# A hybrid decoder layer on eight cores: queries and keys rotated before they are squared, merged heads stored as rows

## The chip, the cores and the metric

The kernel runs on the 8 cores of one Trainium2 chip. Each core computes one half (2048 tokens) of one of four sequences, by the same program and without talking to the others. A core has five engines that run side by side, each through a list of instructions of its own: TensorE (PE, matrix products, its results go to PSUM), VectorE (DVE), ScalarE (ACT), GpSimd (POOL) and SyncE (SP, which here only issues DMAs). They wait for each other by semaphores. The metric is the device time of the slowest core, in microseconds: before the change a median of 1563.85 us over 3 runs (1562.1 to 1567.37).

## The reference, cut to what matters

One layer: a normalised input is projected by `w_in`, a retention branch and an attention branch are computed, gated and added, and an MLP and a gated per-layer embedding follow. The change touches the attention branch and its meeting with the gates:

```python
aq = rmsnorm(aq.reshape(B, S, N_GROUPS, ATT_HEADS, ATT_HD), q_gain[:, None, :])
ak = rmsnorm(ak.reshape(B, S, N_GROUPS, ATT_HEADS, ATT_HD), k_gain[:, None, :])
aq = rotate(aq...); ak = rotate(ak...)
for g, (window, dilation) in enumerate(ATT_PATTERNS):      # (128,1), (512,4), (2048,16)
    o_g, lse_g = dilated_window_attention(aq[:, :, g], ak[:, :, g], av[:, :, g], window, dilation)
wts = softmax(stack(lses), axis=0)
o = einsum('gbsh,gbshd->bshd', wts, stack(outs))
att_branch = o.reshape(B, S, ATT_W) @ w_att_out
gate_r, gate_a = split(sigmoid(gl + b_gate), 2)
x = x + (gate_r * ret_branch + gate_a * att_branch) @ w_o
```

The RMS norm of a head divides by a root of the mean of its squares. That factor is one number for each token and head, so it can be applied after the rotation.

## The kernel before, in words

The program of a core goes through six stages: the state of the retention from the preceding half, the retention of its own 2048 tokens, the attention, the gates with the output projection, the MLP, and the last embedding. The attention has three parts, `GROUPS`: dilation 16 (16 residue classes, each with one preceding and one own block of 128 tokens), dilation 4 (4 classes, one preceding and four own blocks) and dilation 1 (one preceding and 16 own blocks). Keys and values are projected for every block (`zk`, `zv`), queries for own blocks only (`zq`).

A key or query tile of 128 tokens and 4 heads is an item n. It lies in the PSUM bank `pz[n % 2]` and takes these steps, each on one engine: `sq`, ScalarE squares each head and sums it into `ss4`, the squares themselves going to the scratch tile `tB` (L1235); `ab`, VectorE multiplies by the cosines into `tA` (L1422) and, with halves swapped, by the sines into `tB` (L1424); `ln`, ScalarE turns the sums into an inverse root by a logarithm and an exponential (L1242, L1249); `add`, GpSimd adds `tA` and `tB` (L1704); `sc`, VectorE multiplies by the inverse root into `qkf` (L1450; not for keys of dilation 16, whose factor goes into the exponential); `tr`, TensorE transposes the four heads into the bank `pt` (L799); `cp`, a copy to `kst` or `qT` (VectorE L1441, in dilation 1 for keys ScalarE L1255). The next item of the same bank waits on `b_ab`, the end of the rotation. Values are cast by ScalarE from `pz[2]` (`vc`, L1265). The scores `S` of a query block (L995, in dilation 1 after a mask product L990), their exponentials `ex`, masks `mk` and the weighted sum `U` (L1015, L1016) follow two steps later. `ut` adds `U` to what the earlier groups left in HBM; in dilation 1 that is the merge tile `mg` (L1478), `ob` divides by the denominator (L1482, L1486), TensorE transposes `ob` (`ob_tr`), ScalarE copies the result to `oTt` (`ob_cp`, L1260), and SyncE stores it in `scr_o`, already transposed. The gates load four such tiles at a time into `oTg` (L1839), one buffer for all four groups of tokens.

All engines walk through one table `SEQ` of events, sorted by a planned time, and take from it what is theirs. So the planned times of `Att` set the order of the work on every engine, with a step of 6.9 us for an own block and 3.9 us for a preceding one, and the semaphores set when it runs. In the gates, `seq_gates` orders for each of 32 column groups: gate products `gz` and their sigmoids `sg`, the products `rz` and `bz` with `w_ro` and `w_ao`, and VectorE's products. `ROWS` says after which of them SyncE loads rows of x and the next `oTg`.

## Time and profile before

| | before |
|---|---|
| median of 3 runs | 1563.85 us |
| profiled execution | 1561.74 us, its span 1560.6 us |
| spans of the eight cores | 1545.2 to 1560.6 us |
| busy, share of the span | PE 93%, DVE 45%, ACT 40%, POOL 50% |
| attention, about 318 to 772 us | of it PE idle some 7 to 10% in each stage |
| gates | from 772 to 1035 us |

The profile is one execution on the slowest core. A busy share is a mean over stages with different limits. The chain of work that ended last goes mostly through TensorE; what another engine does costs time only where TensorE then waits. In rows of a timeline the columns are start (us), duration (us), engine, line, operation, tile written and tile read; in square brackets stands how long the engine was idle before it and what released it. Records of TensorE overlap by the depth of its pipeline, so a product of eight matmuls reads 1.89 us and takes 1.73.

### The profile page before, as it was taken

The numbers are of one execution on the slowest core, as the hardware profiler recorded it, in microseconds if no ns is written. First come the engines' busy times: TensorE is split into PE (matmuls) and PEld (weight loads), VectorE is DVE, ScalarE is ACT, GpSimd is POOL, SyncE is SP. The second block draws the span as 40 slices with busy tenths as digits, with TensorE's granted clock in tenths as the row PEclk, the third lists the DMA queues.
The fourth block names the chain that finished last, engine by engine and source line by source line (L and its number), as shares of the span: only waits on it lengthen the run. The fifth ranks groups of instructions, "written<-read, shape, count | busy, mean of one in ns | idle before, by whom it ended". The sixth has DMA issues, their size and how long they took to land.

```text
span 1560.6 us, 27486 instructions; the slowest of 8 cores (1545.2 to 1560.6 us)
## 1 busy us (share of the span) xinstructions
PE 1447.4 (93%) x7671; PEld 734.8 (47%) x7824; DVE 696.8 (45%) x1172; ACT 620.2 (40%) x2102; POOL 778.3 (50%) x801
## 2 busy tenths in 40 slices
PE   4979999889899899999889999998999999999998
PEld 2435544356666555555444444443444444444443
DVE  2635666455656777777622333420320410401444
ACT  3833443267667666677612222222013022022322
POOL 3736777557666777866422222245126035045444
PEclk9999999899999999999999999999999999999999
DMA  7994565713422723547682203298330331201544
GB/s 170 223 200 78 99 132 105 114 43 73 87 66 50 157 75 101 113 111 143 114 136 84 73 18 84 54 149 135 54 55 1 55 54 22 34 14 22 123 119 116
DMA packets 177250, 142.65 MB, mean 91 GB/s; under 512 B 97232, under 2 KB 156496, under 8 KB 177104
## 3 DMA queue, kind: packets, MB, share of 16 engines
q1 hardware_dynamic: 131296, 91.96, 23.5%
q0 software_dynamic: 45808, 48.93, 20.9%
q8 instruction: 69, 1.13, 0.3%
q14 instruction: 77, 0.63, 0.1%
HBM read 150.19 MB, written 19.14 MB: 109 GB/s over the span
## 4 chain that ended last, share of the span: by engine, by line
PE 72%; DMA 8%; issue 6%; DVE 5%; ACT 4%; POOL 3%; SPq 1%; DVEq 0%; ACTq 0%; POOLq 0%
PE pz L794 42%; PE ps L794 21%; DMA sb_actT<-sb_rb 2%; PE pt L799 2%; PE po L794 2%; DMA sb_rtb<-rtabs 2%; DVE sb_tB L1424 1%; DMA sb_actT<-sb_xnE 1%; ACT sb_tB L1235 1%; DVE sb_qkf L1450 1%; POOL sb_kf L1617 1%; PE ps L995 1%; DMA sb_oTg<-scr_o 1%; DMA sb_wb<-w_in 1%; ACT sb_rb L1218 1%
## 5 line engine op out<-in xcount | busy, mean ns | idle before, releaser
L794 PE MATMUL pz<-sb_wb,sb_hT_own 128*128 128x512 bf16 x1611 | 384.2, 381 | 4.6 <-DVE sb_rtB L1346 1.2
L1589 POOL TENSOR_TENSOR sb_aT<-sb_rl 128x512 bf16<-128x512 f32 x128 | 133.3, 1045 | 244.0 <-ACT sb_rl L1152 243.9
L794 PEld LDWEIGHTS pz<-sb_wb,sb_hT_own 128*128 128x128 bf16 x1664 | 177.0, 113 | 138.7 <-issue 4.5
L794 PE MATMUL pz<-sb_actT,sb_wu 128*128 128x512 bf16 x1004 | 223.2, 382 | 5.2 <-ACT sb_rl L1152 4.1
L794 PE MATMUL ps<-sb_wdn,sb_aT 128*128 128x512 bf16 x1002 | 222.5, 379 | 3.2 <-DVE sb_x_t L1519 2.0
L1152 ACT ACTIVATE sb_rl<-pz 128x512 f32<-128x512 f32 x128 | 76.4, 597 | 318.1 <-PE pz L794 306.6
L1704 POOL TENSOR_TENSOR sb_tA<-sb_tA,sb_tB 128x512 f32<-128x512 f32 x85 | 127.6, 1502 | 97.9 <-DVE sb_tB L1424 95.7
L1519 DVE TENSOR_TENSOR sb_x_t<-ps,sb_x_t 128x512 f32<-128x512 f32 x64 | 44.1, 691 | 266.2 <-PE ps L794 266.2
L794 PEld LDWEIGHTS pz<-sb_actT,sb_wu 128*128 128x128 bf16 x1024 | 100.7, 98 | 127.1 <-issue 7.9
L794 PEld LDWEIGHTS ps<-sb_wdn,sb_aT 128*128 128x128 bf16 x1024 | 100.1, 98 | 123.1 <-issue 2.5
L1235 ACT ACTIVATE sb_tB<-pz 128x128 f32<-128x128 f32 x468 | 123.0, 281 | 40.3 <-PE pz L794 38.9
L794 PE MATMUL pz<-sb_wb,sb_hT_pre 128*128 128x512 bf16 x446 | 112.8, 392 | 22.6 <-DVE sb_rtB L1346 11.9
L794 PE MATMUL pz<-sb_hT_own,sb_Wg 128*128 128x512 bf16 x486 | 112.5, 382 | 3.7 <-ACT sb_gr L1295 3.3
L1295 ACT ACTIVATE sb_gr<-pz,sb_bgT 128x512 f32<-128x512 f32 x64 | 43.7, 687 | 163.4 <-PE pz L794 163.4
L1422 DVE TENSOR_TENSOR sb_tA<-pz,sb_cg 128x512 f32<-128x512 f32 x117 | 80.2, 686 | 43.0 <-ACT sb_tB L1235 41.1
L1235 ACT ACTIVATION_READ_ACCUMULATOR sb_tB<-pz 128x1 f32 x468 | 99.1, 212 | 0.0
L1496 DVE TENSOR_TENSOR sb_m<-ps,sb_gr 128x512 f32<-128x512 f32 x63 | 43.2, 691 | 111.8 <-PE ps L794 104.9
L794 PEld LDWEIGHTS pz<-sb_wb,sb_hT_pre 128*128 128x128 bf16 x464 | 55.1, 128 | 62.5 <-issue 32.7
L1424 DVE TENSOR_TENSOR sb_tB<-pz,sb_cg 128x512 f32<-128x512 f32 x117 | 79.6, 680 | 0.0
L794 PEld LDWEIGHTS pz<-sb_hT_own,sb_Wg 128*128 128x128 bf16 x496 | 48.8, 98 | 62.4 <-issue 4.8
L799 PE MATMUL pt<-sb_ident,sb_qkf 128*128 128x128 bf16 x468 | 45.1, 218 | 30.7 <-DVE sb_qkf L1450 23.5
L1519 DVE TENSOR_TENSOR sb_x_own_rows<-ps,sb_x_own_rows 128x512 f32<-128x512 f32 x64 | 44.3, 691 | 58.9 <-PE ps L794 58.9
(197 smaller groups left out, 2171.1 us busy)
## 6 DMA issues: line engine op xcount, KB each, us to landing
sb_wb<-w_in POOLq DMA_DIRECT2D x15, 1024.0 KB, 15.3
sb_tab<-atabs SPq DMA_DIRECT2D x69, 128.0 KB, 3.0
scr_att<-sb_ut SPq DMA_DIRECT2D x32, 264.0 KB, 2.0
sb_xt<-x_pre SPq DMA_DIRECT2D x16, 512.0 KB, 8.6
sb_xt<-x_own SPq DMA_DIRECT2D x16, 512.0 KB, 4.6
sb_wu<-w_up POOLq DMA_DIRECT2D x8, 1024.0 KB, 12.5
sb_wdn<-w_down POOLq DMA_DIRECT2D x8, 1024.0 KB, 17.0
y<-sb_ot SPq DMA_DIRECT2D x16, 512.0 KB, 2.9
```

What stands on the lines that cost most here:

```text
L794: ins = pe.matmul(out, l, r, start=(i == 0), stop=(i == n - 1))
L799: ins = pe.transpose(dst[:, off + b * 128:off + (b + 1) * 128], src[:, b * 128:(b + 1) * 128], k.ident[:])
L995: ins = pe.matmul(k.ps[pr][:, c0:c0 + 128], k.kst[(m - 1 + kk) % KR][:, h * 128:(h + 1) * 128], k.qT[i % 3][:, h * 128:(h + 1) * 128], sta ...
L1152: act.activation(out=k.rl1[u % 2][:], in_=k.pz[u % 3][:], func=AF.Relu).then_inc(k.e_rl, 1)
L1235: ins = act.activation(out=k.tB[i % 3][:, hs], in_=k.pz[i % 2][:, hs], func=AF.Square, accum_out=k.ss4[i % 3][:, h:h + 1])
L1295: act.activation(out=k.gr[n % 4][:], in_=k.pz[which][:], func=AF.Sigmoid, bias=k.bgT[:, which * 8 + i % 8:which * 8 + i % 8 + 1]).then_inc ...
L1422: dve.tensor_tensor(out=hv(k.tA[i % 3][:], 4, 128), in0=hv(z, 4, 128), in1=k.cg[i % 4][:, 0:128].unsqueeze(1).to_broadcast([128, 4, 128]), ...
L1424: dve.tensor_tensor(out=k.tB[i % 3][:].rearrange("p (h a f) -> p h a f", h=4, a=2), in0=swap_view(z, 4), in1=halves(k.cg[i % 4][:, 128:256 ...
L1496: dve.tensor_tensor(out=(k.m1, k.m2)[which][:], in0=bank[:], in1=k.gr[n % 4][:], op=ALU.mult).then_inc(k.g_m2, 1)
L1519: dve.tensor_tensor(out=xh, in0=quarters(k.ps[hf][:]), in1=xh, op=ALU.add).then_inc(k.e_x, 1)
L1589: pool.tensor_tensor(out=k.aT[:, j, tg * 512:(tg + 1) * 512], in0=k.rl1[u % 2][:], in1=k.rl1[u % 2][:], op=ALU.mult).then_inc(k.e_aT, 1)
L1704: pool.tensor_tensor(out=out[:], in0=k.tA[i % 3][:], in1=k.tB[i % 3][:], op=ALU.add).then_inc(k.b_add, 1)
```

## The change

Two things change, with their semaphores.

First, an item is rotated as soon as its projection is there: `ab` waits on `b_z` and `sq` waits on `b_ab`. The squares are written back into the bank from which they are read. The next item of the bank waits on `b_sq`. The planned times within an item move: `ab` from 0.7 to 0.1 after the projection, `sq` from 0.1 to 1.4, `ln` from 2.0 to 2.6, `add` from 2.9 to 1.7.

Second, `ob` goes to `scr_o` as it is, tokens on partitions (`ob_st`, planned 7.6 after the scores). The transposes on TensorE, the copy on ScalarE and the tile `oTt` are gone. The gates' loads of `oTg` are DMA transposes. The first group has a buffer of its own, `oTg_t`, and is loaded at step 5 of dilation 1; the second is loaded after column group 1 and no longer after 7.

```diff
-                            ev += [(s - (14.0 if j == 0 else 7.5), "mg_in", j), (s + 4.5, "ob", j), (s + 8.4, "ob_tr", j), (s + 8.8, "ob_cp", j)]
+                            ev += [(s - (14.0 if j == 0 else 7.5), "mg_in", j), (s + 4.5, "ob", j), (s + 7.6, "ob_st", j)]
+                            if j == 5:
+                                ev += [(s + 8.0, "oT_in", 0)]
...
-        return [(e + 0.1, "sq", n), (e - 4.5, "tb", n), (e + 0.7, "ab", n), (e + 2.0, "ln", n), (e + 2.9, "add", n),
+        return [(e + 1.4, "sq", n), (e - 4.5, "tb", n), (e + 0.1, "ab", n), (e + 2.6, "ln", n), (e + 1.7, "add", n),
...
-ROWS = {7: [("own_in", 0)] + [("x_row", t) for t in range(4)], 9: [("x_row", 4)], 11: [("x_row", 5)], 13: [("x_row", 6)],
+ROWS = {1: [("own_in", 0)], 7: [("x_row", t) for t in range(4)], 9: [("x_row", 4)], 11: [("x_row", 5)], 13: [("x_row", 6)],
...
+        self.oTg = [oT_first, oT_a, oT_a, oT_a]
...
             if n >= 2:
-                pe.wait_ge(k.b_ab, n - 1)
+                pe.wait_ge(k.b_sq, n - 1)
...
-        if what == "ob_tr":
-            pe.wait_ge(k.m_ob, i + 1)
-            pe.wait_ge(*pt_copied(k, PT_BEFORE[(what, i)]))
-            transposes(k.pt[:], k.ob[i % 2][:], 4).then_inc(k.m_tr, 1)
...
         if what == "sq":
-            act.wait_ge(k.b_z, i + 1)
+            act.wait_ge(k.b_ab, i + 1)
             if i == 0:
                 act.wait_ge(k.r_qf, NT)
-            if i >= 3:
-                act.wait_ge(k.b_add, i - 2)
             if i >= 3:
                 act.wait_ge(k.b_ln, i - 2)
             for h in range(4):
                 hs = slice(h * 128, (h + 1) * 128)
-                ins = act.activation(out=k.tB[i % 3][:, hs], in_=k.pz[i % 2][:, hs], func=AF.Square,
+                ins = act.activation(out=k.pz[i % 2][:, hs], in_=k.pz[i % 2][:, hs], func=AF.Square,
...
-        if what == "ob_cp":
-            act.wait_ge(k.m_tr, i + 1)
-            if i >= 2:
-                act.wait_ge(k.m_out[i % 2], 16 * (i // 2))
-            act.copy(out=k.oTt[i % 2][:], in_=k.pt[:, 0:512]).then_inc(k.b_cp, 1)
...
-            dve.wait_ge(k.b_sq, i + 1)
+            dve.wait_ge(k.b_z, i + 1)
             dve.wait_ge(k.b_cg, i + 1)
+            if i >= 3:
+                dve.wait_ge(k.b_add, i - 2)
...
     def load_oT(tg):
-        if tg >= 1:
+        if tg == 0:
+            for i in range(2):
+                sp.wait_ge(k.m_out[i], 16 * 2)
+        if tg == 1:
+            sp.wait_ge(k.b_cg, ATT.n)
+        if tg >= 2:
             sp.wait_ge(k.g_bz, 16 * tg)
         for i in range(4):
-            sp.dma_start(out=k.oTg[:, :, i * 128:(i + 1) * 128],
-                         in_=k.scr_o[4 * tg + i].rearrange("p (c t) -> p c t", c=4)).then_inc(k.g_oT, 16)
+            sp.dma_start_transpose(out=k.oTg[tg][:, :, i * 128:(i + 1) * 128], in_=k.scr_o[4 * tg + i]).then_inc(k.g_oT[tg], 16)
...
-        if what == "ob_cp":
-            sp.wait_ge(k.b_cp, ATT.copy_no[("ob_tr", i)])
-            sp.dma_start(out=k.scr_o[i], in_=k.oTt[i % 2][:]).then_inc(k.m_out[i % 2], 16)
-            if i == 13:
-                sp.wait_ge(k.b_cg, ATT.n)
-                load_oT(0)
+        if what == "ob_st":
+            sp.wait_ge(k.m_ob, i + 1)
+            sp.dma_start(out=k.scr_o[i], in_=k.ob[i % 2][:]).then_inc(k.m_out[i % 2], 16)
```

On VectorE, one step of dilation 1, before (`sb_mg` is the merge tile, `sb_ob` the merged heads, `sb_tA` and `sb_tB` the two products of the rotation, `sb_qT` the copy of the transposed query, `sb_qkf` the rescale):

```order
L1478 TENSOR_TENSOR sb_mg_205<-po,sb_mg_205 128x2x129 x2
L1482 RECIPROCAL sb_rl_201<-sb_mg_205 128x4
L1486 TENSOR_TENSOR sb_ob_197<-sb_mg_205,sb_rl_201 128x512
L1441 COPY sb_qT_189<-pt 128x512
L1422 TENSOR_TENSOR sb_tA_169<-pz,sb_cg_163 128x512
L1424 TENSOR_TENSOR sb_tB_172<-pz,sb_cg_163 128x512
L1450 TENSOR_TENSOR sb_qkf_176<-sb_tA_168,sb_rs_1_61 128x512
```

The same step of the changed kernel:

```order
L1470 TENSOR_TENSOR sb_mg_203<-po,sb_mg_203 128x2x129 x2
L1474 RECIPROCAL sb_rl_199<-sb_mg_203 128x4
L1478 TENSOR_TENSOR sb_ob_197<-sb_mg_203,sb_rl_199 128x512
L1414 TENSOR_TENSOR sb_tA_169<-pz,sb_cg_163 128x512
L1416 TENSOR_TENSOR sb_tB_172<-pz,sb_cg_163 128x512
L1433 COPY sb_qT_189<-pt 128x512
L1442 TENSOR_TENSOR sb_qkf_176<-sb_tA_168,sb_rs_1_61 128x512
```

The rotation of the newest query has moved ahead of the copy `sb_qT`. In dilation 4 the copy moves in the same way, behind `ut` and the rotation. In dilation 16 the copy moves behind the rotation of the own key, and the copy of the first key of a residue behind the rotation of the other one.

On ScalarE, one step of dilation 1, before (`sb_E` are the exponentials, `sb_ss` the sums of squares, `sb_vaug` the values):

```order
L1275 ACTIVATE sb_E_192<-ps 128x512 x2
L1235 ACTIVATE sb_tB_170,sb_ss_0_54<-pz 128x128 x4
L1260 COPY sb_oTt_199<-pt 128x512
L1255 COPY sb_kst_185<-pt 128x512
L1265 CAST sb_vaug_180<-pz 128x4x128
L1242 ACTIVATE sb_ln_0_57<-sb_ss_0_54,sb_epsc 128x4
L1249 ACTIVATE sb_rs_0_60<-sb_ln_0_57 128x4
L1235 ACTIVATE sb_tB_171,sb_ss_1_55<-pz 128x128 x4
L1242 ACTIVATE sb_ln_1_58<-sb_ss_1_55,sb_epsc 128x4
L1249 ACTIVATE sb_rs_1_61<-sb_ln_1_58 128x4
```

The same step of the changed kernel:

```order
L1266 ACTIVATE sb_E_192<-ps 128x512 x2
L1238 ACTIVATE sb_ln_2_59<-sb_ss_2_56,sb_epsc 128x4
L1245 ACTIVATE sb_rs_2_62<-sb_ln_2_59 128x4
L1251 COPY sb_kst_185<-pt 128x512
L1231 ACTIVATE pz,sb_ss_0_54<-pz 128x128 x4
L1256 CAST sb_vaug_180<-pz 128x4x128
L1238 ACTIVATE sb_ln_0_57<-sb_ss_0_54,sb_epsc 128x4
L1245 ACTIVATE sb_rs_0_60<-sb_ln_0_57 128x4
L1231 ACTIVATE pz,sb_ss_1_55<-pz 128x128 x4
```

The copy to `sb_oTt` is gone, the squares write to `pz`, and the logarithm of the query stands behind the exponentials. In dilation 16 the order of ScalarE is the same before and after.

On SyncE, step 5 of dilation 1 of the changed kernel (`sb_tab` is a table of cosines and sines, `scr_o` the merged heads in HBM):

```order
L1937 DMA sb_mg_203<-scr_att 128x528
L1940 DMA scr_o<-sb_ob_197 128x512
L1836 DMA_TRANSPOSE sb_oTg_t<-scr_o 128x4x128 x4
L1912 DMA sb_tab_160<-atabs 128x256
L1937 DMA sb_mg_200<-scr_att 128x528
```

Before, four plain loads of `sb_oTg` stood behind the fourteenth store.

## Rows read from the trace of the kernel before

**Rows 1.** The page, the chain that ended last, shares of the span by engine.
```profile
PE 72%; DMA 8%; issue 6%; DVE 5%; ACT 4%; POOL 3%; SPq 1%; DVEq 0%; ACTq 0%; POOLq 0%
```

**Rows 2.** Waits of TensorE, 330 to 508 us: waiter <- releaser, total us, times, longest.
```profile
PE pt L799 <- DVE sb_qkf L1450: 12.7, 14, 0.9
```

**Rows 3.** Waits of TensorE, 508 to 640 us.
```profile
PE pt L799 <- DVE sb_qkf L1450: 10.1, 17, 0.9
```

**Rows 4.** Waits of TensorE, 640 to 772 us.
```profile
PE pt L799 <- ACT sb_oTt L1260: 6.7, 13, 0.8
```

**Rows 5.** Timeline of one residue of dilation 16.
```profile
423.12 0.41 DVE L1441 COPY sb_kst<-pt 128x512 bf16<-128x512 bf16 x1
...
424.05 0.22 ACT L1235 ACTIVATION_READ_ACCUMULATOR sb_tB<-pz 128x1 f32 x1
...
424.44 0.69 DVE L1422 TENSOR_TENSOR sb_tA<-pz,sb_cg 128x512 f32<-128x512 f32 x1 [0.91 <-ACT sb_tB L1235]
424.81 0.21 ACT L1249 ACTIVATE sb_rs<-sb_ln 128x4 f32<-128x4 f32 x1
425.05 0.68 DVE L1424 TENSOR_TENSOR sb_tB<-pz,sb_cg 128x512 f32<-128x512 f32 x1
...
426.33 0.59 ACT L1265 CAST sb_vaug<-pz 128x512 bf16<-128x512 f32 x1
...
429.06 0.38 PE L799 MATMUL pt<-sb_ident,sb_qkf 128*128 128x128 bf16 x4 [0.91 <-DVE sb_qkf L1450]
```

**Rows 6.** The chain in order of time, 700 to 760 us: start, us, what.
```profile
704.03 1.14 ACT sb_tB L1235 x8
```

**Rows 7.** Timeline of one step of dilation 4.
```profile
560.44 0.22 PE L1015 MATMUL po<-sb_vaug,sb_E 128*128 128x129 bf16 x1
...
563.49 0.61 PE L995 MATMUL ps<-sb_qT,sb_kst 128*128 128x128 bf16 x8
...
567.61 0.22 PE L1015 MATMUL po<-sb_vaug,sb_E 128*128 128x129 bf16 x1
```

**Rows 8.** Timeline, entry of the gates.
```profile
783.89 0.22 PE L1015 MATMUL po<-sb_vaug,sb_E 128*128 128x129 bf16 x1
...
784.39 0.76 DVE L1478 TENSOR_TENSOR sb_mg<-po,sb_mg 128x258 f32<-128x258 f32 x2 [10.29 <-PE po L1016]
...
788.42 1.86 PE L794 MATMUL ps<-sb_oTg,sb_wao_t 128*128 128x512 bf16 x4 [3.91 <-DMA sb_oTg<-scr_o]
...
793.53 3.62 PE L794 MATMUL pz<-sb_hT_own,sb_Wg 128*128 128x512 bf16 x15
```

**Rows 9.** Timeline of dilation 1, and the times of all `ob`.
```profile
706.13 0.22 PE L1015 MATMUL po<-sb_vaug,sb_E 128*128 128x129 bf16 x1
706.81 1.67 PE L794 MATMUL pz<-sb_wb,sb_hT_own 128*128 128x512 bf16 x7
710.27 0.38 PE L990 MATMUL ps<-sb_am,sb_ident 128*128 128x512 bf16 x1
714.09 0.22 PE L1015 MATMUL po<-sb_vaug,sb_E 128*128 128x129 bf16 x1
715.13 0.75 DVE L1478 TENSOR_TENSOR sb_mg<-po,sb_mg 128x258 f32<-128x258 f32 x2
716.33 1.23 DVE L1486 TENSOR_TENSOR sb_ob<-sb_mg,sb_rl 128x512 bf16<-128x512 f32 x1 [0.17 <-DVE sb_rl L1482]
...
L1486 DVE TENSOR_TENSOR sb_ob<-sb_mg,sb_rl x16: 691/1232/1416, 661.0 to 785.6; 128x512 bf16<-128x512 f32 x16
```

**Rows 10.** SyncE's issues and TensorE at the third token group; a transposing issue.
```profile
891.91 2.81 SPq L1839 DMA_DIRECT2D sb_oTg<-scr_o  x4
...
900.81 1.03 PE L794 MATMUL ps<-sb_oTg,sb_wao 128*128 128x512 bf16 x4
...
L1891 SPq DMA_TRANSPOSE sb_qkT<-sb_qf x14: 1188/1190/1819, 117.1 to 276.6; - x14
```

**Rows 11.** The page, DMA issues: out<-in, count, us to landing.
```profile
sb_qkT<-sb_qf SPq DMA_TRANSPOSE x14, 2.4
```

More of the change, by code:

```diff
@@ L218, in __init__ @@
         self.n = n
-        uses = [w for w in in_time(ev) if w[0] in ("tr", "ob_tr")]
+        uses = [w for w in in_time(ev) if w[0] == "tr"]
         self.copy_no = {w: i + 1 for i, w in enumerate(uses)}
@@ L306, in pt_users @@
 def pt_users():
-    uses = [w for w in SEQ if w[0] in ("x_tr", "rb_tr", "qk_tr", "tr", "ob_tr")]
+    uses = [w for w in SEQ if w[0] in ("x_tr", "rb_tr", "qk_tr", "tr")]
     return dict(zip(uses[1:], uses[:-1]))
@@ L504, in tiles @@
         self.ob = ring("ob", [128, 512], BF16, 2)
-        self.oTt = ring("oTt", [128, 512], BF16, 2)
         self.rl = ring("rl", [128, 4], F32, 2)
@@ L514, in tiles @@
         self.mg = [mg0, mg1]
+        oT_first = tile("oTg_t", [128, 4, 512], BF16)
         self.at = free_at
@@ L519, in tiles @@
         self.wro = tile("wro", [128, 8, 1024], BF16)
-        self.oTg = tile("oTg", [128, 4, 512], BF16)
+        oT_a = tile("oTg", [128, 4, 512], BF16)
         self.gr = ring("gr", [128, 512], F32, 3)
@@ L674, in sems @@
         self.w_o_s = s("w_o")
-        self.g_oT = s("g_oT")
+        self.g_oT = [s("g_oT%d" % i) for i in range(4)]
         self.g_gz = s("g_gz")
@@ L1029, in pe_program @@
                         pe.wait_ge(k.w_g, 64)
-                        pe.wait_ge(k.b_ab, ATT.n)
+                        pe.wait_ge(k.b_sq, ATT.n)
                     for c in range(6):
@@ L1069, in pe_program @@
             if i % 8 == 0:
-                pe.wait_ge(k.g_oT, 64 * (tg + 1))
+                pe.wait_ge(k.g_oT[tg], 64)
             if i >= 1:
                 pe.wait_ge(k.g_m2, 2 * i)
-            group(k.ps[1][:], [(wao[:, c, c0:c0 + 128], k.oTg[:, c, :]) for c in range(4)]).then_inc(k.g_bz, 1)
+            group(k.ps[1][:], [(wao[:, c, c0:c0 + 128], k.oTg[tg][:, c, :]) for c in range(4)]).then_inc(k.g_bz, 1)
         if what == "d":
@@ L1299, in act_program @@
             if i == 0:
-                act.wait_ge(k.m_ob, NT)
-                act.wait_ge(k.m_out[0], 16 * 8)
-                act.wait_ge(k.m_out[1], 16 * 8)
+                act.wait_ge(k.b_cp, ATT.n)
+                act.wait_ge(k.b_ut, 6 * NT)
             act.wait_ge(k.d_new, 2 * i + 2)
@@ L1484, in dve_program @@
             if i >= 2:
-                dve.wait_ge(k.m_tr, i - 1)
+                dve.wait_ge(k.m_out[i % 2], 16 * (i // 2))
             dve.tensor_tensor(out=hv(k.ob[i % 2][:], 4, 128), in0=u[:, :, 0:128],
@@ L1835, in load_oT @@
     def load_oT(tg):
[L1836 removed]
+        if tg == 0:
[4 more added lines that the diff above has]
+        if tg >= 2:
             sp.wait_ge(k.g_bz, 16 * tg)
         for i in range(4):
[L1839 to L1840 removed]
+            sp.dma_start_transpose(out=k.oTg[tg][:, :, i * 128:(i + 1) * 128], in_=k.scr_o[4 * tg + i]).then_inc(k.g_oT[tg], 16)
     def load_x(t):
+        if t == 0:
+            sp.wait_ge(k.g_bz, 16)
         if t in (8, 9):
@@ L1949, in sp_program @@
             sp.wait_ge(k.m_ob, NT)
+            load_oT(1)
             sp.dma_start(out=k.gmlp_b[:], in_=bcast_rows(k.g_mlp, D)).then_inc(k.c_gnorm, 16)
-            load_oT(1)
         if what == "oT_in":
```

1 line of the change is left out of this document (removed).

## The prediction, made before the changed kernel ran

> **What bounds the kernel now.** I read the page's chain first: 72% of the span lies on TensorE [rows 1], and nothing else has a tenth of it. So a gain must come out of TensorE's own idle time or out of its work. The waits of TensorE, stage by stage, come next [rows 2 to 4]. In the dilation-16 stage (330 to 508 us) its transposes wait 14 times, 12.7 us together, 0.91 us each, for the rescaled query or key tile `qkf`. In the dilation-4 stage (508 to 640) it is 17 times, 10.1 us. In the dilation-1 stage (640 to 772) that wait is nearly gone and another stands there, 13 times and 6.7 us, for ScalarE's copy `oTt` of the transposed merged heads. At the entry of the gates TensorE waits 3.91 us for the load of `oTg` [rows 8]. That is 33 us that the change can reach, of 1560.6.
>
> **Dilation 16, the rotation first.** The timeline of one residue [rows 5] shows what holds the rescale up. VectorE copies a key at 423.12 (0.41), is idle 0.91 us until ScalarE's squares of the query are done, and rotates from 424.44: two products of 0.69 and 0.68, starts 0.61 apart, 1.29 together. Then it must rotate another key before it rescales the query, and TensorE's transpose waits for that until 429.06. Without the wait for the squares the rotation runs from 423.45 to 424.74. ScalarE's four squares (1.14 us, [rows 6]) follow about 0.17 later, the gap between the end of the squares now (424.05 + 0.22) and 424.44: 424.91 to 426.05. The logarithm and exponential end 0.75 after the squares (425.02 now), so at 426.8. The next rotation is long done. The rescale can stand at 427.0 to 427.7, and the transpose, which TensorE would reach at 429.06 - 0.91 = 428.15, no longer waits.
>
> What is late next is ScalarE. Its order of work in this stage is unchanged, but the first squares end at 426.05 and not at 424.27, so the following squares run from 427.0 to 428.15 and the cast of the values, today at 426.33, from 428.06 to 428.66. The projection of the own values needs that bank and would start at 428.39. It starts near 428.7: 0.3 to 0.35 us of new wait. Around the loop the last squares of a residue come 0.05 to 0.1 us late for the exponentials too. I take 0.91 - 0.35 - 0.06 = 0.5 us for each of the 14: 7.0 us. The bounds: all of it (12.7 us), or a loss of 0.1 each (-1.4 us) if rotating and squaring by turns costs 0.3 us more at each of its three handovers.
>
> No row shows ScalarE writing to PSUM. The nearest is the same square with its output in SBUF, 1.14 for four [rows 6]; I take the same, between 0.8 and 1.5. The Trainium skill (ScalarE: Activation LUTs, Step-by-step: what each stage is for) says that "ScE→PSUM is faster than ScE→SBUF"; by that rule the cast is less late and this stage gains more than my 7.0. No row here shows by how much. The output tile was scratch before and is scratch now, so its new place costs nothing else; a bank is free for the projection after rotation and squares, as before, in the other order.
>
> **Dilation 4.** Here the table moves VectorE's copy of the transposed query (`qT`) behind the next rotation, and the scores S need that copy. From the first matmul of U at 560.44 [rows 7]: VectorE sees the first half after 0.5 (783.89 to 784.39, [rows 8]), adds for 0.76, rotates for 1.29, copies for 0.42, and TensorE starts some 0.3 later; with 0.08 of overlap at each joint the scores start at 563.5. Now they start at 563.49 in the record and could come 0.6 earlier without the wait. So the wait moves from the transpose to the scores; I take 0.1 us a step, 16 steps, 1.6 us. Bounds: 10.1 us (all), or -0.25 a step, -4 us, if the addition starts 0.75 after U.
>
> **Dilation 1, merged heads as rows.** The four transposes of `ob` (0.22 us) and the wait of 0.50 behind them leave TensorE's order; ScalarE loses a copy of 0.6. From S to U TensorE now takes 710.27 to 714.09, 3.82 us [rows 9]; 3.10 is left. From U to S it takes 4.14 (706.13 to 710.27), and there VectorE comes in again, because `qT` now stands behind the rotation: merge at 0.5, `ob` 1.20 later (715.13 to 716.33), `ob` for 0.69 to 1.23, and the query's projection, which runs from 706.81, is seen no sooner than 2.55 after U. With the short `ob` the rotation starts at 2.6, the copy at 3.8, the scores at 4.5; with the long one at 4.8. The long `ob` is the usual one now, with an addition of GpSimd beside it; that addition falls earlier in the new order, so I take the short one: 3.10 + 4.5 = 7.6 against 7.96, 0.36 us for each of 14 steps, 5.0 us. Bounds: 10.1 us (0.72 a step) and -0.34 a step, -4.8 us, with the longest `ob` (1.42) and slow handovers.
>
> **Entry of the gates.** The first load of `oTg` is issued now behind 14 stores, amid weight loads. In the new kernel it stands at step 5 of that stage, in a buffer of its own, some 60 us ahead: its 3.91 us go. Behind it TensorE ran at the lower of its levels: four matmuls took 1.86 us at 788.42, against 1.03 at 900.81 [rows 8, 10]. New: U ends at 784.35, the first product with `wao_t` at 785.2, the eight with `wro_t` at 786.9, and the next waits for VectorE, which has merge, `ob` and two products to do from 784.39, until about 787.6. The third gate product starts at 788.5 and not at 793.53: 5.0 us. Bounds 2.5 to 6.5.
>
> **SyncE.** A transposing issue takes 1.19 us (up to 1.82), and lands in 2.4 [rows 10, 11]; a plain one takes some 0.6. Four are 4.8 us. Only the third token group is tight: its loads are issued at 891.91 and read at 900.81, 8.9 us later; 4 x 1.19 + 2.4 = 7.2, with the longest issues 9.7. I take nothing. The source here is HBM, and no row shows a transpose from there. The Trainium skill (DMA: Bandwidth & Descriptors, Latency and other measured facts) puts an HBM access at 0.2 us on average and 2 us under high load; by it the sum would be 9.2 us and the wait 0.3. In the merge stage four such issues hold back a table load that is three steps ahead. Cost: none.
>
> **Sum.** 7.0 + 1.6 + 5.0 + 5.0 = 18.6 us. The profiled execution took 1561.74 us (span 1560.6), so 1543.1; the median of three runs is 2.1 higher, so 1545.
>
> **The rivals.**
> A, the full gain: order and handovers cost nothing, 12.7 + 10.1 + 10.1 + 5.0 = 37.9 us, 1526. For it: every wait in [rows 2 to 4] is one that the change takes away or moves. Against it: the cast behind the squares and the copies behind the rotation, whose starts are worked out above.
> B, rotating and squaring by turns eats the gain of dilation 16: 11.6 us are left, 1552. For it: the cast would stand 2.3 us later in the residue than now (426.33 to 428.66), and all of ScalarE's later work behind it.
> C, slower: VectorE's queue. `qT` waits behind a rotation which waits for a projection and, in the last stage, for `ob`. If that makes the scores 0.3 us a step later than now in 30 steps (-4.8 and -4.8), with dilation 16 at -1.4 and the gates at +5, the time is 1570. It decides from scores more than 4.86 us after U in the last stage.
> D, the transposes from HBM land late: 3 to 6 us in the third token group, with the rest as forecast, 1550.
> E, the change does not do what it says: another wait holds the same step in all three stages and TensorE's period stays; only small change is left, 1562.
>
> **How the numbers follow.** Forecast 0.50 (its own range 1538 to 1551), A 0.12, B 0.17, C 0.08, D 0.06, E 0.07. Times of one kernel can be told apart from about 0.3%, 4.7 us: faster is under 1559.2. A, B, D and the forecast lie there, less a little of B: 0.84. Same takes E and the rest of B, 0.09; slower is C, 0.07. The range to hold 8 in 10 goes from near A to past B: 1531 to 1557.
>
> **What would show it.** Right: in dilation 16 no wait for `qkf` and a short one of the value projection for the cast; in dilation 4 a wait of the scores for `qT` and a period of 7.0 to 7.2; in dilation 1 a period near 7.6 with the scores waiting for `qT`; no wait for the `oTg` load, first matmuls of the gates at full clock. Wrong: waits for `qkf` still there, a cast later than 428.7 in its place in the residue, a wait for the load at the third token group, or a squares quartet that is far from 1.14 us.

## The result, and the profile after

The changed kernel takes 1560.01 us (median of 8 runs), the kernel before 1567.69 us beside it (8 runs). The ratio is 0.9956, with a 95% interval of 0.9936 to 0.9975: some 7 us faster, between 4 and 10. The forecast was 18.6 us less than before and a time between 1531 and 1557. So the direction is right and the size is not. (The forecast started from a median of 1563.85 us before, and beside the changed kernel the same kernel took 3.8 us more; the difference of the two is the fairer measure.) (In a few executions of either kernel the cores of a die run slower; the ratios leave these out.)

The page's chain of the changed kernel, shares of the span by engine, to be held against [rows 1]:

```profile
PE 63%; DVE 10%; issue 8%; DMA 7%; ACT 7%; POOL 3%; SPq 1%; DVEq 1%; ACTq 0%; POOLq 0%
```

TensorE's share of the chain fell from 72% to 63%, VectorE's doubled from 5% to 10% and ScalarE's went from 4% to 7%: more steps now end on these two. Whose work it is can be read in the waits of TensorE, on core 0, the slowest: first dilation 16 (330 to 508 us), then dilation 4 (508 to 640), dilation 1 (640 to 772) and the gates with what follows (772 to 1070). Columns: what waited, what released it, total us, times, longest.

```profile
PE pt L801 <- DVE sb_qkf L1442: 10.1, 14, 0.7
PE pt L801 <- DVE sb_kst L1433: 4.5, 1, 4.5
...
PE pt L801 <- DVE sb_qkf L1442: 9.5, 11, 1.4
...
PE ps L992 <- DVE sb_qT L1433: 4.9, 13, 1.0
...
PE pz L796 <- ACT sb_gr L1286: 3.3, 1, 3.3
PE pz L796 <- POOL sb_mT_a L1746: 2.7, 1, 2.7
```

Against [rows 2 to 4] and [rows 8]: the wait for `oTt` is gone, that for the load of `oTg` is gone, but the wait for `qkf`, 12.7 and 10.1 us before, is still there with 10.1 and 9.5 us, and 4.5 us stand once for `sb_kst` at the start of the attention, where the kernel before waits 2.8.

How long each stage lasts, in us, as the median of the eight cores, from the first and last instruction of a tile in the trace of each kernel. "Start" runs from the last `sb_rP` of the retention to the first copy into `sb_ut`; the three dilations run to their last write of `sb_ut` or `sb_mg`; "gates" runs from there to the first product with `sb_wu`.

| kernel | start | dilation 16 | dilation 4 | dilation 1 | gates |
|---|---|---|---|---|---|
| before | 28.7 | 171.4 | 132.7 | 134.4 | 245.5 |
| changed | 30.5 | 169.9 | 135.1 | 128.3 | 244.8 |
| changed, minus before | +1.8 | -1.5 | +2.4 | -6.1 | -0.7 |
| forecast | 0 | -7.0 | -1.6 | -5.0 | -5.0 |

Four terms of the sum missed: dilation 16 by 5.5 us, dilation 4 by 4.0, the gates by 4.3, the start by 1.8. Dilation 1 did 1.1 better. The stages of the table add up to 4.1 us of the 7. They don't cover the stages before, where the cores differ by 10 us from one another in both kernels, and they come from one execution each; the slowest cores of these two executions took 1561.74 and 1558.13 us, 3.6 apart.

The timeline of a residue of dilation 16 in the changed kernel, core 0, shows what happened to the rescale:

```profile
435.11 0.68 DVE L1416 TENSOR_TENSOR sb_tB<-pz,sb_cg 128x512 f32<-128x512 f32 x1
435.78 0.42 DVE L1433 COPY sb_kst<-pt 128x512 bf16<-128x512 bf16 x1
436.01 1.27 POOL L1696 TENSOR_TENSOR sb_qkf<-sb_tA,sb_tB 128x512 bf16<-128x512 f32 x1
436.20 1.64 DVE L1442 TENSOR_TENSOR sb_qkf<-sb_tA,sb_rs 128x512 bf16<-128x512 f32 x1
437.08 0.56 ACT L1256 CAST sb_vaug<-pz 128x512 bf16<-128x512 f32 x1
437.25 1.17 POOL L1683 TENSOR_TENSOR sb_cg<-sb_tab,sb_qgs 128x256 f32<-128x256 f32 x1
437.76 0.68 DVE L1414 TENSOR_TENSOR sb_tA<-pz,sb_cg 128x512 f32<-128x512 f32 x1
438.08 0.38 PE L801 MATMUL pt<-sb_ident,sb_qkf 128*128 128x128 bf16 x4 [0.73 <-DVE sb_qkf L1442]
```

The rescale (L1442) takes 1.64 us. GpSimd's `add` started 0.19 us ahead of it and ran to 437.28. The rescale's end, 437.84, is 0.56 us after that. Over its 85 instructions it is so as a rule; the second row of this pair is GpSimd's add in the same kernel (min, median and max in ns):

```profile
L1442 DVE TENSOR_TENSOR sb_qkf<-sb_tA,sb_rs x85: 673/1627/2211, 343.2 to 772.3; 128x512 bf16<-128x512 f32 x85
L1696 POOL TENSOR_TENSOR sb_qkf<-sb_tA,sb_tB x32: 1257/1272/1283, 328.1 to 506.5; 128x512 bf16<-128x512 f32 x32
```

In the kernel before, core 6, a residue has the same two instructions the other way round:

```profile
427.52 0.68 DVE L1424 TENSOR_TENSOR sb_tB<-pz,sb_cg 128x512 f32<-128x512 f32 x1
428.12 0.68 DVE L1450 TENSOR_TENSOR sb_qkf<-sb_tA,sb_rs 128x512 bf16<-128x512 f32 x1
428.41 1.53 POOL L1704 TENSOR_TENSOR sb_qkf<-sb_tA,sb_tB 128x512 bf16<-128x512 f32 x1 [1.26 <-DVE sb_tB L1424]
```

There the rescale stands directly behind the rotation on VectorE's own queue, starts first and takes 0.68; GpSimd's add comes second and takes 1.53 instead of 1.27. The new table puts a copy of 0.42 us between rotation and rescale. That is enough for GpSimd to be first. VectorE spends 118.9 us on rescales now (85 of 1399 ns on the page) against 59.7 before (85 of 702 ns). The order of the starts decides: in the changed kernel, core 0, 67 rescales begin with an instruction of GpSimd already under way (median 1.70 us) and 17 begin ahead of the one beside them (0.69, none longer).

The rule is in the Trainium skill (SBUF — State Buffer, Who interferes with whom): a VectorE instruction with two inputs in SBUF contends with a GpSimd instruction that reads SBUF, and whichever starts first holds what they share for its whole length. The trace agrees, within the 0.12 us by which the rescale's 0.56 behind the add fall short of its 0.68: the rescale reads `tA` and `rs` from SBUF and is held up; the rotation at 437.76, which reads PSUM and one SBUF tile, takes its 0.68 us with GpSimd's product of 437.25 to 438.42 beside it. The page bore on this change and the prediction did not use it.

### The profile page after: what moved, and what is told of

It reads as the page before. It is cut to its first block, busy times and chain, and to the rows that moved or that the text cites. A ratio compares the mean times of both kernels' runs of the same rounds, so it can differ in the third digit from the quotient of the medians.

```text
span 1557.1 us, 27281 instructions; the slowest of 8 cores (1542.9 to 1557.1 us)
## 1 busy us (share of the span) xinstructions
PE 1444.4 (93%) x7607; PEld 730.5 (47%) x7760; DVE 750.7 (48%) x1172; ACT 614.9 (39%) x2086; POOL 785.4 (50%) x801
## 4 chain that ended last, share of the span: by engine, by line
PE 63%; DVE 10%; issue 8%; DMA 7%; ACT 7%; POOL 3%; SPq 1%; DVEq 1%; ACTq 0%; POOLq 0%
PE pz L796 36%; PE ps L796 21%; ACT pz L1231 3%; DMA sb_actT<-sb_rb 3%; DMA sb_rtb<-rtabs 2%; DVE sb_qkf L1442 2%; DVE sb_tB L1416 2%; PE po L796 2%; ACT sb_E L1274 2%; DVE sb_tA L1414 1%; DMA sb_actT<-sb_xnE 1%; POOL sb_kf L1609 1%; PE pt L801 1%; DMA sb_wb<-w_in 1%; PE ps L997 1%
## 5 line engine op out<-in xcount | busy, mean ns | idle before, releaser
L1231 ACT ACTIVATE pz<-pz 128x128 f32<-128x128 f32 x468 | 124.0, 265 | 117.0 <-DVE sb_tB L1416 116.6
L1696 POOL TENSOR_TENSOR sb_tA<-sb_tA,sb_tB 128x512 f32<-128x512 f32 x85 | 116.8, 1374 | 83.3 <-DVE sb_tB L1416 83.3
L1442 DVE TENSOR_TENSOR sb_qkf<-sb_tA,sb_rs 128x512 bf16<-128x512 f32 x85 | 118.9, 1399 | 3.7 <-ACT sb_rs L1245 2.6
L1231 ACT ACTIVATION_READ_ACCUMULATOR pz<-pz 128x1 f32 x468 | 87.5, 187 | 0.1
## 6 DMA issues: line engine op xcount, KB each, us to landing
sb_tab<-atabs SPq DMA_DIRECT2D x69, 128.0 KB, 3.4
```

The costliest lines, as they stand in the source:

```text
L1231: ins = act.activation(out=k.pz[i % 2][:, hs], in_=k.pz[i % 2][:, hs], func=AF.Square, accum_out=k.ss4[i % 3][:, h:h + 1])
L1442: dve.tensor_tensor(out=hv(k.qkf[i % 4][:], 4, 128), in0=hv(k.tA[i % 3][:], 4, 128), in1=k.rs4[i % 3][:].unsqueeze(2).to_broadcast([128, 4 ...
L1696: pool.tensor_tensor(out=out[:], in0=k.tA[i % 3][:], in1=k.tB[i % 3][:], op=ALU.add).then_inc(k.b_add, 1)
```

## The experiments

Two questions stood at the start. Is the stretched rescale (theory A) what ate the gain of the two wide stages, or does the new order of rotation and squares itself set a bound (theory B)? And which of the two edits brought the 7 us?

**VectorE's old order.** One number of the table.

```diff
-        return [(e + 1.4, "sq", n), (e - 4.5, "tb", n), (e + 0.1, "ab", n), (e + 2.6, "ln", n), ...
+        return [(e + 1.4, "sq", n), (e - 4.5, "tb", n), (e + 0.7, "ab", n), (e + 2.6, "ln", n), ...
```

> The changed kernel with one number altered: the rotation is planned at e+0.7 instead of e+0.1, which puts VectorE's rows back in the order of before (copy, rotation, rescale), where the changed kernel has rotation, copy, rescale. All rows of the other engines stay where they are. Theory A (the rescale is stretched): because a copy of 0.4 us stands between rotation and rescale, GpSimd's add of the same rotation starts 0.1 us ahead of VectorE's rescale and holds it, 0.68 becomes 1.6 us, and TensorE then waits 0.7 us for sb_qkf fourteen times. Expected: mean rescale back from 1.40 us to 0.8 or less, the dilation-16 stretch down from 169.9 us by 4 to 7, the dilation-4 stretch back from 135.0 to 132 to 133, in all 6 to 9 us below the changed kernel, 1551 to 1554 us. Theory B (rotation and squares of one bank go by turns, and that chain of the two engines is what eats the gain): rescale may shorten, but the two stretches stay within 1 us and the time within 2 us of the changed kernel. Theory C (the copy now behind the rotation would be late): the changed order was the better one, and this is 1 to 3 us slower.

Measured: 1594.36 us, ratio to before 1.0171 (1.0142 to 1.0201). The rescale is back at 682 ns (median), as theory A wants, and the kernel is 34 us slower than the changed one. Theory C had the sign, and a tenth of the size. Dilation 16 takes 185.5 us, dilation 4 153.3. TensorE's wait for `qkf` hardly falls with the short rescale: 9.5 us in 15 places from 345 to 535 us (core 0). The timeline of core 0, dilation 16:

```profile
457.02 0.43 DVE L1433 COPY sb_kst<-pt 128x512 bf16<-128x512 bf16 x1 [0.77 <-PE pt L801]
457.36 0.68 DVE L1414 TENSOR_TENSOR sb_tA<-pz,sb_cg 128x512 f32<-128x512 f32 x1
457.96 0.68 DVE L1416 TENSOR_TENSOR sb_tB<-pz,sb_cg 128x512 f32<-128x512 f32 x1
458.56 0.68 DVE L1442 TENSOR_TENSOR sb_qkf<-sb_tA,sb_rs 128x512 bf16<-128x512 f32 x1
458.79 0.26 ACT L1231 ACTIVATE pz<-pz 128x128 f32<-128x128 f32 x1 [1.10 <-DVE sb_tB L1416]
...
459.90 0.57 ACT L1256 CAST sb_vaug<-pz 128x512 bf16<-128x512 f32 x1
460.61 0.63 PE L796 MATMUL pz<-sb_wb,sb_hT_own 128*128 128x512 bf16 x2 [0.74 <-ACT sb_vaug L1256]
```

A chain through all the engines: the rotation waits behind a copy, the copy for TensorE's transposes, ScalarE's squares for the rotation, the cast for the squares, and TensorE's next projection 0.74 us for the cast. Before the change the squares did not wait for VectorE, so a rotation behind a copy harmed nothing there. With rotation first it does. So the early place of the rotation in the table is not the free choice it looks like; in this table it brings the stretched rescale with it.

**Rotation, rescale, copy.** The other way to put the two together: the rescale planned at e + 3.4 instead of e + 4.4.

> The changed kernel with the rescale planned at e+3.4 instead of e+4.4: VectorE's order becomes rotation, rescale, copy. The rotation keeps its early place, the rescale follows it directly, and the copy of kst comes 0.7 us later. Theory A (stretched rescale): the rescale falls to 0.7 to 0.9 us on the mean, and the time falls as in the other order or a little more, since the rotation isn't held up by the copy: 5 to 9 us below the changed kernel. Theory B (turns of rotation and squares): no change beyond 2 us. If instead the rescale then stands waiting for the rs of the squares (which now end after the rotation), VectorE stalls ahead of it 0.3 to 0.8 us per step, and the copies behind it are late: 2 to 5 us slower than the changed kernel, with qT or kst as what TensorE waits for.

Measured: 1593.6 us, ratio 1.0172 (1.0143 to 1.02). Dilation 16 is 174.5 us, dilation 4 149.3, dilation 1 144.7. The last sentence of the expectation holds, at several times the size. The view of the tile `qkf` (core 3) and TensorE's waits from 330 to 515 us in that kernel:

```profile
  ACT sb_rs L1245: 63.0, 64
...
PE pt L801 <- DVE sb_kst L1433: 20.0, 16, 5.1
```

The rescale, in front of the copy, stalls for the inverse root 63 us in 64 places, and the copies of the keys are late behind it. In the other two dilations it is the copy of the query: the scores wait 14.8 us for `qT` in dilation 4 (515 to 660 us), and the mask product ahead of them 22.3 us in dilation 1 (660 to 810). So this run can't say what the stretch alone costs either.

**Each edit alone.** First the rotation edit on the kernel before; then the changed kernel with the rotation edit taken back, so that rows and transposing loads are left.

> The kernel before with the rotation edit alone: rotation straight from the projection, squares afterwards into the PSUM bank, planned as in the changed kernel; the merged heads are transposed on TensorE and stored as before. Theory A: dilation-16 and dilation-4 stretches as in the changed kernel (170 and 135 us), the dilation-1 stretch near that of before (134 us, as the transposes of the merged heads and their ScalarE copies stay there), entry as before (2.5 us): the edit alone is worth nothing, 0 to 2 us slower than before, 1567 to 1570 us. Rival: the rotation edit brought the 6 us of the dilation-1 stretch (period 7.96 to 7.46), and this is 4 to 7 us faster than before.

> The changed kernel with the rotation edit taken back: squares first, from PSUM to SBUF, rotation behind them, all planned as before; the merged heads are stored as rows and transposed by the gates' loads. Theory A: dilation-16 171.4 and dilation-4 132.7 us as before, dilation-1 near 129 and the entry into the gates near 0 us: 7 to 10 us faster than before, 1558 to 1561 us, thus the same as the changed kernel or up to 3 us faster than it. Rival (the two edits are needed together, or rotation brought the gain): dilation-1 stays at 133 to 134 us, and only the entry's 3 us are won, 1564 to 1565 us.

Measured: the rotation alone 1567.02 us, ratio 1.0004 (0.9981 to 1.0028); the rows alone 1561.74, ratio 0.9965 (0.9947 to 0.9982). Stages as above:

| kernel | start | dilation 16 | dilation 4 | dilation 1 | gates |
|---|---|---|---|---|---|
| rotation alone | 30.3 | 169.8 | 134.9 | 134.9 | 245.3 |
| rows alone | 28.8 | 171.4 | 132.5 | 133.2 | 244.9 |

The rotation alone is as theory A has it: its stages are those of the changed kernel up to dilation 4, its 85 rescales take 118.3 us (page), and it is worth nothing. The rows alone keep dilation 1 at 133.2, as the rival says. On the whole time the rows alone can't be told from the changed kernel (0.9965 against 0.9956, and the intervals overlap).

Start, dilation 16 and dilation 4 belong to the rotation alone (+1.6, -1.6, +2.2: together +2.2 us). The gain of dilation 1 belongs to neither: +0.5 with the one, -1.2 with the other, -6.1 with both. The steps of that stage on core 1, by the starts of the mask product, are mostly 7.96 to 8.05 us long before, 7.88 in the median with the rotation alone (four of them 8.2 and more), 7.87 with the rows alone and 7.47 with both. The two halves of a step show why. From the mask product to the first matmul of U it is 3.83 us before, 3.37 with the rotation alone, 2.83 with the rows alone and 2.83 with both; from U to the next mask product 4.14, 4.54, 5.05 and 4.64 (medians, core 1). The rows shorten the first half by 1.0 us and lengthen the second by 0.9; the early rotation gives 0.4 of that back. Without the rotation edit the transposes' wait for `oTt` turns into one for `qT` ahead of the scores. In the kernel with rows alone, core 1, 645 to 772 us:

```profile
PE ps L992 <- DVE sb_qT L1433: 7.7, 12, 1.6
```

That is 1.0 us more than the wait it replaces ([rows 4], 6.7 us in 13).

**GpSimd's add made to wait for the copy.** The early rotation stays; where a copy stands between a rotation and the next rescale, the `add` of that rotation waits for the copy, so that VectorE is first again.

```diff
             pool.wait_ge(k.b_ab, i + 1)
+            if i in COPIES:
+                pool.wait_ge(k.b_cp, COPIES[i])
```

`COPIES` is read off VectorE's row of work: for each `ab` followed by a `cp` and then a `sc`, the number of that copy.

> The changed kernel with one wait added on GpSimd: where a copy stands between a rotation and the next rescale on VectorE, GpSimd's add of that rotation waits for the copy. No row moves on any engine. In the changed kernel the add starts 0.1 to 0.2 us ahead of the rescale and the rescale then takes 1.6 us; with the wait both are released together, VectorE's own queue is the quicker, and the rescale should take 0.68 us and the add 1.5 to 1.6 us. Theory A (stretched rescale costs TensorE the 0.7 us at sb_qkf in every step): dilation-16 stretch from 169.9 to 160 to 165 us, dilation-4 from 135.0 to 131 to 133, dilation-1 as it is, 6 to 12 us below the changed kernel, 1548 to 1554 us. Theory B (VectorE's rotation, ScalarE's squares and cast behind it, TensorE's next projection form a loop that sets the step, and the rescale is not on it): rescale shorter, stretches within 1.5 us of the changed kernel. Theory C (the add of a key is now 0.6 us late and its transposes wait): 1 to 4 us slower.

Measured: 1554.74 us, ratio to before 0.9931 (0.9918 to 0.9944). The timeline of dilation 16, core 1 (lines are 11 to 13 higher in this kernel):

```profile
450.53 1.92 PE L807 MATMUL pz<-sb_wb,sb_hT_own 128*128 128x512 bf16 x8 [0.29 <-ACT pz L1242]
450.80 0.41 DVE L1444 COPY sb_kst<-pt 128x512 bf16<-128x512 bf16 x1
451.31 0.69 DVE L1453 TENSOR_TENSOR sb_qkf<-sb_tA,sb_rs 128x512 bf16<-128x512 f32 x1
451.42 1.71 POOL L1709 TENSOR_TENSOR sb_qkf<-sb_tA,sb_tB 128x512 bf16<-128x512 f32 x1 [0.29 <-DVE sb_kst L1444]
452.19 0.57 ACT L1267 CAST sb_vaug<-pz 128x512 bf16<-128x512 f32 x1
452.29 0.39 PE L812 MATMUL pt<-sb_ident,sb_qkf 128*128 128x128 bf16 x4
452.91 1.92 PE L807 MATMUL pz<-sb_wb,sb_hT_own 128*128 128x512 bf16 x8 [0.23 <-ACT sb_vaug L1267]
```

The rescale takes 0.69, the add 1.71, and the transposes at 452.29 wait for nothing. Both theories hold a part. A: the wait for `qkf` is gone from the step. B: 0.29 and 0.23 us of it come back at once, as waits for the squares' bank and for the cast. The residue takes 10.98 us (start of one copy after the mask, 447.40, to the next, 458.38), against 11.20 in the changed kernel (432.32 to 443.52) and 11.36 before (439.67 to 451.03, core 0). Dilation 16 is 168.4 us (I had said 160 to 165), dilation 4 130.1, dilation 1 129.8 (1.5 more than without the wait). The stages carry the reading here: on the whole time the interval touches that of the changed kernel (0.9936 to 0.9975).

**The add over a quarter of its columns.**

```diff
-            pool.tensor_tensor(out=out[:], in0=k.tA[i % 3][:], in1=k.tB[i % 3][:], op=ALU.add)...
+            pool.tensor_tensor(out=out[:, 0:128], in0=k.tA[i % 3][:, 0:128], in1=k.tB[i % 3][:, 0:128], op=ALU.add)...
```

This kernel leaves out the sine part of three of the four heads, so its result is not the layer's; the keys of dilation 16 are transposed four times from the first head. All instructions of the other engines stay.

> The changed kernel with GpSimd's add of the two halves of a rotation over 128 columns instead of 512 (the other heads keep only their cosine part, and unscaled keys are transposed from head 0 four times); all instructions and their order stay. The add should take 0.4 to 0.5 us alone instead of 1.27. Theory A, with the two engines taking turns at what they share: the rescale that starts 0.1 to 0.2 us behind the add takes 0.68 plus what is left of the add, 0.9 to 1.1 us instead of 1.64, and sb_qkf's wait of 0.7 us per step goes to 0 to 0.2; dilation-16 stretch 160 to 165 us, dilation-4 131 or less (there the add itself is in the chain too). If the stretch were not from the add, the rescale stays at 1.6 us. Theory B: rescale short, dilation-16 within 1.5 us of 169.9.

Measured: 1546.04 us, ratio 0.9876 (0.986 to 0.9891). Core 0, the two tiles as above:

```profile
L1443 DVE TENSOR_TENSOR sb_qkf<-sb_tA,sb_rs x85: 674/895/1247, 340.3 to 761.6; 128x512 bf16<-128x512 f32 x85
L1697 POOL TENSOR_TENSOR sb_qkf<-sb_tA,sb_tB x32: 447/455/462, 326.9 to 498.6; 128x128 bf16<-128x128 f32 x32
```

The add is 0.82 us shorter and the rescale, still behind it, 0.73 us. The order of both is as in the changed kernel, only the length of GpSimd's instruction differs: the stretch is the add's remaining time. Dilation 16 falls to 165.9 us (-4.0 against the changed kernel), dilation 4 to 132.2 (I had said 131 or less) and dilation 1 to 126.0. That is not a price for the stretch alone, as the add itself lies in the chain to the transposes. TensorE still waits 13 times 0.2 us for the cast, much as with the wait on GpSimd (12 times), and most residues take 10.94 to 10.98 us in both kernels: what is left of a residue there is the loop of theory B, and no longer the rescale.

**ScalarE's cast ahead of the squares**, in the kernel with VectorE's old order and in the changed one: `vc` planned at 3.1 instead of 3.6 (from the fifth block on).

> The kernel with VectorE's old order (copy, rotation, rescale), which had the dilation-16 stretch at 185.5 and the dilation-4 stretch at 153.3 us, with one more number altered: ScalarE casts the value projection before it squares, not after. In that kernel TensorE waited 0.74 us twice per step for the cast, which stood behind squares, which stood behind a rotation, which stood behind a copy from TensorE's own transposes. Theory D (this loop through all three engines is what made that kernel 15 us slower): with the cast ahead of the squares the wait for sb_vaug goes, dilation-16 falls to 165 to 175 us and dilation-4 to 130 to 140. Rival (the rotation being 0.4 us later is itself the cost, through the bank that the squares free for the next projection): the waits move to the pz bank of the squares and the stretches fall by under 5 us each.

> The changed kernel with ScalarE's cast of the value projection put ahead of the squares (planned at 3.1 instead of 3.6), nothing else. Its cast ended 437.64 where the next value projection isn't asked for yet, so I hold it for unbound in the dilation-16 step: the squares, the ln and the rs of that rotation come 0.57 us later, and the rescale waits for rs where it did not. Theory A: 0 to 3 us slower than the changed kernel in dilation 16 and 4, as the cast was not late. Theory D (the loop of the three engines bounds the changed kernel too, below the waits that the trace names): 3 to 8 us faster.

Measured: 1585.34 us (one run) and 1576.95 us, ratio to before 1.0069 (1.0056 to 1.0082). In the old order the wait for the cast is gone, but dilation 16 only falls from 185.5 to 180.4 us and dilation 4 from 153.3 to 149.6: the wait has moved to the squares' bank, as the rival says, and my theory D of a single loop falls. In the changed kernel the same swap makes dilation 16 186.5 us instead of 169.9. TensorE's waits there, core 5, 345 to 535 us:

```profile
PE pt L801 <- DVE sb_qkf L1442: 11.5, 15, 1.4
PE pz L796 <- ACT pz L1231: 5.9, 15, 0.6
PE po L1017 <- POOL sb_E L1700: 4.3, 14, 0.5
```

I had expected 0 to 3 us. Now the squares end 0.57 later and the weighted sum waits for the masks as well. The wait for `qkf` is the same in the changed kernel on this core (11.5 us in 15 places from 343 to 513 us), so the two new waits, 10.5 us over the whole stage (354 to 541), are what the view names of the 16.6 us. The other 6.2 stand in TensorE's records: they cover 164.6 us of the stage instead of 158.4, with the same products and a granted clock of 1.00 in both. A product that does not have to wait overlaps the record ahead of it by 0.16 us (1.89 against 1.73), and 30 more of them wait now: by this estimate 4.8 of the 6.2 us are waiting time that a view of waits does not count. What is shown is that ScalarE's order behind the rotation has no slack in this stage.

**The start alone, and all of it together.** The third rotation now stands ahead of the retention's last rows on VectorE, and the copy of `kst` behind the next one; TensorE's transposes of `rb` wait 4.5 us for it. So the first four rotations are planned as before (e + 0.7 for n < 4). Then the same with GpSimd's wait, in dilations 16 and 4 only.

> The changed kernel with the rotations of the first four items alone planned as before (e+0.7). That takes the third rotation and the copy of kst back behind the retention's last rows: in the changed kernel TensorE waits 4.5 us there for sb_kst ahead of the transposes of sb_rb, against 2.8 us with the old order. Theory: the stretch from the last sb_rP to the first sb_ut copy falls from 30.5 to 28.8 us and the time by 1 to 2 us against the changed kernel. Rival: the 1.7 us are waited for again at the next rotation, and the time is within 0.5 us of the changed kernel.

> The changed kernel with GpSimd's add waiting for the copy in the dilation-16 and dilation-4 stretches only (in the dilation-1 stretch that wait had made the step 7.54 instead of 7.47 us), and with the first four items' rotations planned as before. If the stretched rescale, the late start and the wait in the dilation-1 stretch are separate terms, this adds them up: dilation-16 168.4, dilation-4 130, dilation-1 128.3, start 28.8 instead of 30.5 us: 3 us below the kernel with the wait alone (1554.7), 1551 to 1552 us. Rival: the terms aren't separate, since the phase in which a stretch is entered decides its first steps; then 1553 to 1556 us.

Measured: with the start alone 1558.46 us (median of three), ratio to before 0.9939 (0.9918 to 0.996), and a start of 27.9 us instead of 30.5. On the whole time that can't be told from the changed kernel (0.9936 to 0.9975), so the reading rests on the stages. The stage is 2.6 us shorter on the medians and nothing of it is waited for later (169.9, 135.0, 128.1 after it). All together: 1551.28 us, ratio 0.99 (0.9885 to 0.9914), as said (1551 to 1552). Stages 27.9, 168.9, 130.0, 128.0. This kernel is faster than both kernels of the case, clear of the intervals. The terms add up, so they are separate ones. The wait at the start, and TensorE's waits from 515 to 790 us, core 1:

```profile
PE pt L812 <- DVE sb_kst L1444: 2.8, 1, 2.8
...
PE ps L1008 <- DVE sb_qT L1444: 6.5, 12, 0.5
PE ps L1003 <- DVE sb_qT L1444: 6.0, 13, 1.6
```

The `qkf` wait has given way to one for `qT` in dilation 4 too, as the prediction had it, 0.54 us a step; the stage is faster all the same.

## Why the prediction was right or wrong

**Dilation 16, forecast -7.0, measured -1.5.** The failing step is "the rescale can stand at 427.0 to 427.7, and the transpose ... no longer waits". It took the rescale's length, 0.68 us, from a row in which it stood directly behind the rotation, and moved it behind a copy without asking what GpSimd does in these 0.4 us. It costs 0.95 us a rescale, and 0.73 of the 0.91 us of waiting at the transposes stayed. The late squares and cast that the prediction names next are there: with GpSimd's wait added, TensorE loses 0.52 us to them where I had 0.35 + 0.06, and the residue gains 0.38 where I had 0.5. Over the stage that makes -3.0 and not -7.0: two residues still wait 1.03 us for `qkf`, and 2.1 us stand where the first tiles of dilation 4 are transposed (1.4 in the changed kernel), which falls into this stretch. So the stretched rescale is 1.5 of the 5.5 us missed in this stage; the other 4.0 are a gain per residue that was put too high and was not to be had in all 14.

**Squares into PSUM** took 265 ns and 187 to read the sum, each, in dilation 16 (some 180 of them), against 277 and 207 into SBUF. But they start further apart, 0.28 us and not 0.25, and four of them with their sums take 1.21 us against 1.14: in the rotation-alone kernel as in the changed one, and 1.14 with the rows alone. So the size lies in the range of 0.8 to 1.5, and "the same" is 0.07 us short, in each place of the loop above. The quoted rule of the Trainium skill (ScalarE: Activation LUTs, Step-by-step: what each stage is for), that PSUM is the faster target, agrees with the single record by 12 ns and not with the row of four; the cast came no earlier by it. Whether the target or the bank being read and written at once makes the 0.07, no run here separates.

**Dilation 4, forecast -1.6, measured +2.4.** The same step. The scores were to wait for `qT` instead of the transposes for `qkf`; instead the transposes wait on, 9.5 us in 11 places ([rows 3]: 10.1 in 17), since 34 rescales take 50.7 us here (core 0) against 25.6 for 36 before. The stretch costs more here than in dilation 16: the run with GpSimd's wait takes 5.0 us off this stage. With VectorE first again the stage is -2.6 to -2.7, and the scores wait for `qT` as described.

**Dilation 1, forecast -5.0, measured -6.1.** The period was put at 7.6 against 7.96, and the trace has 7.46. The two reasons given hold, less work between the scores and U and the scores waiting for `qT` after it, but the size is partly luck: 2.83 us from the mask product to U where I had 3.10, and 4.64 from there on where I had 4.5 with the short `ob`. The `ob` was not short: it took 1.06 us in the median on core 1. And the rotation, which the prediction counts in this stage only as a cost, is needed: with the rows alone the second half is 5.05 and the stage gains 1.2. Two consecutive steps, core 0:

```profile
716.97 0.38 PE L992 MATMUL ps<-sb_am,sb_ident 128*128 128x512 bf16 x1 [0.35 <-DVE sb_qT L1433]
...
724.43 0.38 PE L992 MATMUL ps<-sb_am,sb_ident 128*128 128x512 bf16 x1 [0.35 <-DVE sb_qT L1433]
```

**Gates, forecast -5.0, measured -0.7.** The mechanism at the entry was right: no wait for the load, the first products with `wao_t` at the short 1.02 us, the second behind a wait of 0.55 for VectorE. For the core I read, the size was right as well: from the last `mg` to the second group of `Wg` it had 8.8 us and the changed kernel has 3.8. But that was core 6, and it was the core with the latest load of all: on cores 0 and 5 of the same run it was 5.0 and 6.2. From the last `mg` to the first product with `wu` the cores before took 244.6, 244.6, 244.9, 245.2, 245.8, 245.8, 247.5 and 250.1 us. A stretch at which only one core is slow was read as the kernel's. On the median of the cores the entry gained 2.1 us (5.9 to 3.8), and most of that goes again at the end of the stage. There TensorE waits 2.65 us for `sb_mT_a` in both kernels, and what follows runs at one of two speeds. In the changed kernel, core 3 and core 0:

```profile
1004.60 1.89 PE L796 MATMUL pz<-sb_wo,sb_mT_a 128*128 128x512 bf16 x8 [2.65 <-POOL sb_mT_a L1746]
...
1016.53 3.38 PE L796 MATMUL pz<-sb_wo,sb_mT_a 128*128 128x512 bf16 x8 [2.65 <-POOL sb_mT_a L1746]
```

The granted clock is 0.68 from 1015 to 1020 us on core 0, and 1.00 in the same place of the program on core 3 (1003 to 1008). It is 1.7 us. By the time from the first product with `wao_t` to the first with `wu`, five of the eight cores show it in the changed kernel (245.2 against 243.5 us), and two in the kernel before (244.7 and 246.4 against 243.0). With the rotation alone it is seven, with the rows alone all eight, so it is tied to neither edit. No run here says why; the cause stays open.

**The start, forecast nothing, measured +1.8.** I did not look at where the new table changes the order ahead of the first residue. The third rotation and a copy changed places there, once, and that costs 1.8 us, as much as dilation 16 gained; the run with the old order for four items gives it back.

**SyncE.** "Cost: none" was right: an issue takes 1.26 us in the median, landing 4.9 for the first group, and on core 0 no product waits for `oTg`. The third group had all landed 7.2 us after its first issue (889.13 to 896.29), as the sum had it, and is first read at 898.46. By the figure of the Trainium skill (DMA: Bandwidth & Descriptors, Latency and other measured facts) the estimate was 9.2 us and a wait of 0.3; the trace shows neither.

**All terms.** The table's stages fall 14.5 us short of the sum. The stretched rescale makes 6.5 of it by the run with GpSimd's wait (1.5 and 5.0), the gates 4.3, the start 1.8, the rest of dilation 16 4.0; against that dilation 4, without the stretch, and dilation 1 did better by 1.0 and 1.1.

Of the rivals, B came nearest in the saving (11.6 us against 7) and E in the time (1562 against 1560). The loop that B names is there (0.52 us a residue). E's "another wait holds the same step in all three stages" is not: dilation 1 gained its 6.1. The first cause was one that none of them held. That is why the range ended at 1557: with no rival for the price of an unchanged instruction in a new neighbourhood, little between B and E had a chance.

## What to carry to other kernels

An instruction's duration belongs to the row's neighbours as well: before moving a VectorE instruction with two SBUF inputs, look which GpSimd instruction becomes ready with it and which of the two will start first; one short copy in between can turn 0.68 us into 1.6. When an order is turned round (rotate, then square), look at what now stands behind the first engine in the other's queue, as its slack goes with it. And read a term that hangs on one transfer on all cores, not on the slowest one.
